# Segment sums of a state-space mixer: from per-head masked operands on GpSimd to running sums laid out by TensorE

**Profile.** How to read it: one execution, slowest core, us unless ns; L and a number is a source line. 1 busy time by engine, 2 the same in 40 slices (tenths; PEclk the granted TensorE clock), 3 DMA queues, 4 the chain that set the end, 5 groups by cost and what they waited for, 6 DMA issues and landing times.

```text
span 1913.5 us, 27821 instructions
## 1 busy us (share of the span) xinstructions
PE 1866.2 (98%) x10559; PEld 1628.5 (85%) x10559; DVE 1449.9 (76%) x1265; ACT 1170.8 (61%) x939; POOL 342.9 (18%) x275
## 2 busy tenths in 40 slices
PE   6999999999999999999999999999999999999997
PEld 6999878899999998878888888888888888888886
DVE  5775667755455675666798888989988898988887
ACT  4555554333335545544767777777777777777775
POOL 1047670000000058740290000000000000000020
PEclk9999999999999999999999999999999999999999
DMA  8444544355452444445599999999999999999994
GB/s 315 177 145 154 187 146 178 139 179 190 179 195 98 175 169 161 169 154 209 190 364 374 379 368 379 381 389 384 368 381 384 380 380 370 382 383 374 383 406 181
DMA packets 74258, 521.29 MB, mean 272 GB/s; under 512 B 8144, under 2 KB 8400, under 8 KB 13136
## 3 DMA queue, kind: packets, MB, share of 16 engines
q1 hardware_dynamic: 71280, 509.34, 70.2%
q0 software_dynamic: 2912, 11.01, 1.6%
HBM read 509.83 MB, written 10.49 MB: 272 GB/s over the span
## 4 chain that ended last, share of the span: by engine, by line
PE 78%; DVE 8%; POOL 6%; ACT 4%; issue 3%; DMA 1%; SPq 0%; ACTq 0%; DVEq 0%; POOLq 0%
PE psum L1317 75%; POOL proj_r L1245 3%; POOL proj_r L1246 3%; ACT weight_hi L395 2%; DVE weight_lo L662 2%; DVE scr L808 2%; PE psum L1757 1%; DMA weight_raw<-moe_w 1%; DVE weight_raw_r L695 1%; DVE scr L803 1%; ACT proj L463 1%; DVE proj_r L695 1%; DMA weight_raw<-mix_w 0%; DVE proj L686 0%; PE psum L1685 0%
## 5 line engine op out<-in xcount | busy, mean ns | idle before, releaser
L662 DVE TENSOR_TENSOR weight_lo<-weight_raw,weight_hi 128x2048 fp32r<-128x2048 f32 x141 | 324.5, 2303 | 236.3 <-ACT weight_hi L395 235.5
L1317 PE MATMUL psum<-h_hi,weight_hi 128*128 128x256 f32 x1248 | 359.1, 288 | 9.1 <-DVE h_lo L665 6.5
L395 ACT ACTIVATE weight_hi<-weight_raw 128x2048 fp32r<-128x2048 f32 x141 | 268.7, 1908 | 142.9 <-PE psum L1317 140.8
L1317 PE MATMUL psum<-h_lo,weight_hi 128*128 128x256 f32 x1248 | 355.6, 285 | 0.0
L1317 PE MATMUL psum<-h_hi,weight_lo 128*128 128x256 f32 x1248 | 355.4, 285 | 0.0
L1317 PE MATMUL psum<-weight_lo,y_hi 128*128 128x512 f32 x768 | 305.2, 397 | 2.5 <-DVE weight_raw_r L695 2.5
L1317 PE MATMUL psum<-weight_hi,y_hi 128*128 128x512 f32 x768 | 301.6, 393 | 2.4 <-DVE y_lo L665 1.8
L1317 PE MATMUL psum<-weight_hi,y_lo 128*128 128x512 f32 x768 | 299.2, 390 | 0.0
L1317 PE MATMUL psum<-weight_lo,y_lo 128*128 128x512 f32 x672 | 263.3, 392 | 0.0
L1317 PEld LDWEIGHTS psum<-h_hi,weight_hi 128*128 128x128 f32 x1248 | 242.0, 194 | 12.1 <-issue 6.9
L1317 PEld LDWEIGHTS psum<-h_lo,weight_hi 128*128 128x128 f32 x1248 | 242.2, 194 | 0.2
(11 more groups left out here) (306 smaller groups left out, 3211.3 us busy)
## 6 DMA issues: line engine op xcount, KB each, us to landing
proj<-moe_w SPq DMA_DIRECT2D x144, 1024.0 KB, 6.6
weight_raw<-moe_w SPq DMA_DIRECT2D x144, 1024.0 KB, 6.5
weight_raw<-mix_w SPq DMA_DIRECT2D x108, 1024.0 KB, 4.8
first_raw<-moe_w SPq DMA_DIRECT2D x48, 1024.0 KB, 6.7
weight_raw<-ff_w SPq DMA_DIRECT2D x33, 1024.0 KB, 4.7
made_rows<-zeros POOLq DMA_DIRECT2D x1, 4096.0 KB, 17.0
made_rows<-pool_tmp SPq DMA_DIRECT2D x8, 512.0 KB, 5.0
par<-par_in SPq DMA_DIRECT2D x2, 768.0 KB, 9.6
```

The lines of the kernel that those rows point to most:

```text
L395: A(hi[:, slot, :], raw[:, slot, :], ACT.Copy).then_inc(hi_done, 1)
L662: V.tensor_tensor(lo[:, slot, :], raw[:, slot, :], hi[:, slot, :].bitcast(f32), ALU.subtract).then_inc(lo_done, 1)
L1317: return nc.tensor.matmul(o, a, b_, start=start, stop=stop, skip_group_check=True, **k)
```

**Old kernel.**

| | before |
|---|---|
| median of 3 runs | 1914.26 us (1913.28 to 1915.39) |
| profiled execution | 1915.28 us, span 1913.5 us, mean granted clock 0.993 |
| TensorE busy | 1866.2 us, 98% of the span |
| VectorE busy | 1449.9 us, 76% |
| ScalarE busy | 1170.8 us, 61% |
| GpSimd busy | 342.9 us, 18% |

**Computes.**

```python
def segsum_exp(a):
    cs = jnp.cumsum(a, -1)
    diff = cs[..., :, None] - cs[..., None, :]
    l = a.shape[-1]
    mask = jnp.tril(jnp.ones((l, l), bool))
    return jnp.exp(jnp.where(mask, diff, -jnp.inf))
...
    da_cs = jnp.cumsum(da, -1)
    cb = jnp.einsum("bclgn,bcsgn->bcgls", cc, bc)
    scores = cb[:, :, :, None] * segsum_exp(da)
    y_diag = jnp.einsum("bcgkls,bcsgkp->bclgkp", scores, xdt)
```

**Change tried.** The running sums of the step sizes of all heads are made once for each layer, in a new stage `rows` after `conv4`: TensorE multiplies the steps with a triangle of ones, once as rows (48 x 256: sixteen heads, a zero block, the heads again) and once as columns. ACT copies the rows as float32r and VectorE puts the rounding remainder into the last sixteen. In `seg`, a selection of 48 x 128 lays a head's row on all partitions, VectorE subtracts a column and clamps at zero for the two diagonal tiles, and ACT adds a column as bias for the off-diagonal one. The writing of masked operands on GpSimd and their products are gone. The multiplication with `cb` takes three wide instructions for a group instead of eight.

```diff
-    ("xs_T", 1), ("xdt", 1), ("conv4", 1), ("conv5", 1), ("gelu", 1), ("conv6", 1), ("mean", 1), ("conv7", 1), ("var", 1),
+    ("xs_T", 1), ("xdt", 1), ("conv4", 1), ("rows", 0), ("conv5", 1), ("gelu", 1), ("conv6", 1), ("mean", 1), ("conv7", 1), ("var", 1),
...
-        da_hi, da_lo = (sb(n, [P, TT, HEADS], f32r) for n in ("da_hi", "da_lo"))
-        after_r, ones_r = (sb(n, [P, P], f32r) for n in ("after_r", "ones_r"))
+        da = sb("da", [P, TT, 3 * HEADS])
+        run_rows = sb("run_rows", [3 * HEADS, SEQ], f32r)
+        of_head = sb("of_head", [3 * HEADS, HEADS], f32r)
+        run_cols = sb("run_cols", [P, 3, HEADS])
+        ones_r = sb("ones_r", [P, P], f32r)
...
-        seg_in0 = proj_r[:, 30:34, :], proj_r[:, 8:12, :]
-        seg_in1 = tuple(tiles(flat(proj_r[:, n:n + 2, :]), P) for n in (34, 12))
...
                 elif kind == "seg":
-                    act.wait_ge(S["seg_done"], GROUPS * layer + g + 1)
-                    if layer or g:
-                        act.wait_ge(S["y_ps"], GROUPS * layer + g)
-                    A(flat(dec0), bank(4, 2), ACT.Exp)
-                    A(flat(dec1), bank(6), ACT.Exp).then_inc(S["dec_exp"], 1)
+                    n_before = 2 * (GROUPS * layer + g)
+                    act.wait_ge(S["clamped"], n_before + 1)
+                    for n in range(4):
+                        A(dec0[:, n, P:], bank(5)[:, n * P:(n + 1) * P], ACT.Exp, bias=run_cols[:, 2, 4 * g + n:4 * g + n + 1])
+                    A(flat(dec1), flat(dec1), ACT.Exp)
+                    act.wait_ge(S["clamped"], n_before + 2)
+                    A(dec0[:, :, 0:P], dec0[:, :, 0:P], ACT.Exp).then_inc(S["dec_exp"], 1)
+                elif kind == "rows":
+                    act.wait_ge(S["rows_ps"], layer + 1)
+                    A(run_rows[:], bank(4)[0:3 * HEADS, 0:SEQ], ACT.Copy).then_inc(S["rows_hi"], 1)
...
-                        last = V.scalar_tensor_tensor(small[:, 7, t, :], small[:, 6, t, :], -1.0, small[:, 0, 0, :], ALU.mult, ALU.mult)
-                    link(last)
-                    link(V.tensor_copy(da_hi[:], small[:, 7]))
-                    rest(da_lo[:], small[:, 7], da_hi[:], S["da_done"])
+                        for at in (0, 2 * HEADS):
+                            last = V.scalar_tensor_tensor(da[:, t, at:at + HEADS], small[:, 6, t, :], -1.0, small[:, 0, 0, :], ALU.mult, ALU.mult)
+                    last.then_inc(S["da_done"], 1)
...
+                elif kind == "seg":
+                    dve.wait_ge(S["seg_done"], GROUPS * layer + g + 1)
+                    for tile, to in ((1, dec1), (0, dec0[:, :, 0:P])):
+                        for n in range(4):
+                            last = V.tensor_scalar(to[:, n, :], bank(4 + tile)[:, n * P:(n + 1) * P],
+                                                   run_cols[:, tile, 4 * g + n:4 * g + n + 1], 0.0, ALU.add, ALU.min)
+                        last.then_inc(S["clamped"], 1)
                 elif kind == "score":
                     dve.wait_ge(S["dec_exp"], GROUPS * layer + g + 1)
                     dve.wait_ge(S["cb_done"], GROUPS * (layer + 1))
-                    for n in range(4):
-                        V.tensor_tensor(dec0[:, n, :], dec0[:, n, :], cb[:, g, 0:SEQ], ALU.mult)
-                        last = V.tensor_tensor(dec1[:, n, :], dec1[:, n, :], cb[:, g, SEQ:], ALU.mult)
+                    for to, at in ((dec0[:, :, 0:P], 0), (dec0[:, :, P:], P), (dec1, SEQ)):
+                        last = V.tensor_tensor(to, to, cb[:, g:g + 1, at:at + P].broadcast_to([P, 4, P]), ALU.mult)
                     last.then_inc(S["score_done"], 1)
+                elif kind == "rows":
+                    dve.wait_ge(S["rows_hi"], layer + 1)
+                    sums = bank(4)[:, SEQ:SEQ + 3 * HEADS].rearrange("p (t n) -> p t n", t=3)
+                    V.tensor_scalar(run_cols[:, 0:2, :], sums[:, 0:2, :], -1.0, None, ALU.mult)
+                    V.tensor_copy(run_cols[:, 2, :], sums[:, 2, :])
+                    V.tensor_tensor(run_rows[2 * HEADS:, :], bank(4)[2 * HEADS:3 * HEADS, 0:SEQ], run_rows[2 * HEADS:, :].bitcast(f32), ALU.subtract)\
+                        .then_inc(S["run_rows"], 1)
...
+                if layer == 0:
+                    V.memset(da[:, :, HEADS:2 * HEADS], 0.0)
+                    V.tensor_tensor(of_head[:], C_("ident")[0:3 * HEADS, 0:HEADS], C_("ident")[0:3 * HEADS, 2 * HEADS:3 * HEADS], ALU.add)
...
-                gp.wait_ge(S["da_done"], layer + 1)
-                gp.wait_ge(S["ya_lo"], layer + 1)
-                up_and_ones = C_("upto", 0, 2 * P)
-                for g in range(GROUPS):
-                    if g:
-                        gp.wait_ge(S["seg_done"], GROUPS * layer + g)
-                    for part, da in enumerate((da_hi, da_lo)):
-                        if g == 0 and part == 1:
-                            gp.wait_ge(S["cb_ps"], GROUPS * (layer + 1))
-                        for n in range(4):
-                            head = slice(4 * g + n, 4 * g + n + 1)
-                            G.tensor_scalar(seg_in0[part][:, n, :], up_and_ones, da[:, 0, head].bitcast(f32), None, ALU.mult)
-                            last = G.tensor_scalar(seg_in1[part][:, n, :], C_("upto"), da[:, 1, head].bitcast(f32), None, ALU.mult)
-                    last.then_inc(S["seg_in"], 1)
...
+                elif kind == "rows":
+
+                    pe.wait_ge(S["da_done"], layer + 1)
+                    pe.wait_ge(S["xdt_done"], TT * (layer + 1))
+                    for n in range(TT):
+                        mm(bank(4)[0:3 * HEADS, n * P:(n + 1) * P], da[:, n, :], C_("upto"), True, True)
+                    for n in range(TT):
+                        mm(bank(4)[:, SEQ + n * HEADS:SEQ + (n + 1) * HEADS], C_("upto"), da[:, n, 0:HEADS], True, True)
+                    mm(bank(4)[:, SEQ + 2 * HEADS:SEQ + 3 * HEADS], C_("after"), da[:, 0, 0:HEADS], True, True).then_inc(S["rows_ps"], 1)
                 elif kind == "seg":
-                    pe.wait_ge(S["seg_in"], GROUPS * layer + g + 1)
+                    pe.wait_ge(S["run_rows"], layer + 1)
                     pe.wait_ge(S["yd_f"], layer + 1)
                     pe.wait_ge(S["cb_done"], GROUPS * (layer + 1))
-
-                    for n in range(2):
-                        for part in range(2):
-                            mm(bank(4 + n), after_r[:], flat(seg_in0[part][:, 2 * n:2 * n + 2, :]), part == 0, False)
-                        for part in range(2):
-                            mm(tiles(bank(4 + n))[:, :, P:], ones_r[:], seg_in1[part][:, 2 * n:2 * n + 2, :], False, part == 1)
-                    for part in range(2):
-                        last = mm(bank(6), after_r[:], flat(seg_in1[part]), part == 0, part == 1)
+                    for n in range(4):
+                        for t in range(TT):
+                            last = mm(bank(4 + t)[:, n * P:(n + 1) * P], of_head[:, 4 * g + n:4 * g + n + 1].broadcast_to([3 * HEADS, P]),
+                                      run_rows[:, t * P:(t + 1) * P], True, True)
                     last.then_inc(S["seg_done"], 1)
                 elif kind == "y":
                     pe.wait_ge(S["score_done"], GROUPS * layer + g + 1)
```

More of the change, by code:

```diff
@@ L273, in trunk @@
             "ws_masked", "s_done", "pooled", "pool_out", "a_sc", "a_exp", "da_done", "masks_done", "dt_w", "dt_ln", "conv_acc", "conv_done",
-            "z_done", "xs_T", "xdt_done", "cb_ps", "cb_done", "seg_in", "seg_done", "dec_exp", "score_done", "y_ps",
+            "z_done", "xs_T", "xdt_done", "cb_ps", "cb_done", "rows_ps", "rows_hi", "run_rows", "seg_done", "clamped", "dec_exp", "score_done", "y_ps",
             "y_done", "yz_done", "yb_sq_added", "yb_sum", "yb_std", "yb_diag", "yb_rstd", "ya_f", "ya_hi", "ya_lo", "yc_f",
@@ L502, in _ @@
             act.wait_ge(con_loaded, 16)
-            A(after_r[:], C_("after"), ACT.Copy)
             A(ones_r[:], C_("ones"), ACT.Copy).then_inc(S["masks_done"], 1)
```

**Predicted.** TensorE was taken to bound the stretch, 98% busy. Shorter products gain 8.1 us and ended waits 1.9, less 2.4 for the running sums: net 7.6 us off 1914.3, so 1907 us, range 1901 to 1913.

**After the run.** The kernel needs nearly the same time, 0.23% less.

The kernel after takes 1909.29 us, the median of nine runs (1907.11 to 1909.9), against 1913.93 us for the kernel before in its nine. The ratio is 0.9977 (95% interval 0.9967 to 0.9987): 4.6 us less, between 2.5 and 6.3. The profiled execution took 1908.75 us, with a span of 1906.8 us and a mean granted clock of 0.993.

The account below looks back on a forecast made before the run.

Parts of the forecast that it names:

- the side and the size: Whole kernel: 1907 us, range 1901 to 1913; chances 0.68 faster, 0.25 within 0.2%, 0.07 slower.
- the wait: TensorE's six waits of about 0.3 us for GpSimd's masked operands in the mixer would go, saving 1.9 us.
- TensorE would come round 0.3 us earlier without GpSimd: In a mixer group GpSimd only just sets the pace; without it TensorE's round would start 0.3 us earlier.
- the products: In `seg`, eight 128-column products, about 0.95 us a group, replace products of 1.96 us; gain 8.1 us over eight groups.
- its own pace of 0.11 us: Weight loads of sixteen 128-column transposes took 1.73 us, 0.11 us each; taken as the pace of the new `seg` products.
- The fear that float32r at 128 columns runs at half the pace: New `seg` products might take 0.21 us each, leaving a gain of about 1 or 2 us; main road to no change.
- the running sums: New `rows` stage: five plain float32 products per layer on TensorE, costing 2.4 us for both layers.
- Ten passes: Estimate for the five float32 products of `rows` in each layer, at 0.12 us a pass.
- the longer chain: Between `seg` and `y`, clamp, exponential and multiplication get some 2 us longer; expected hidden, with little to spare.
- road to a slower kernel: Chain not hidden: TensorE waits about 2.2 us in each of eight groups, giving about 1924 us; chance of slower 0.07.
- a clamp: VectorE gains eight clamps per group, about 0.28 us each by its 128-column row, 2.2 us.

**Why the prediction was right, and where its terms were off.**

**Main cause.** The kernel became 4.6 us faster (1913.93 to 1909.29 us) because TensorE, which bounds the mixer, needs less time for each of the eight head groups. A group's round, from its first product to that of the next group, went from 20.51 to 19.29 us: 0.59 us because it no longer waits for GpSimd's masked operands, and 0.63 us because the products for the segment sums are shorter. The wait was measured alone: with GpSimd's writing cut to one group for each layer and the products unchanged, a round took 19.92 us and the kernel 1908.88 us. That time saved on the products comes back was shown too: with half of the old products left out and GpSimd unchanged, the stretches of the two layers that hold the groups were 7.3 us shorter in all, and the kernel took 1904.55 us. Part of the gain is given back by the new running sums, about 1.5 us in each layer.

**Right: what bounds, the side and the size.** The forecast was 1907 us, between 1901 and 1913, from TensorE's products and waits. The 141 us of work that left GpSimd were rightly not counted as gain.

**Mis-sized: the wait.** The forecast took 1.9 us, the recorded idle time of six waits. Three groups in each of two layers became 0.59 us faster each by it, 3.5 us. While TensorE waits, its weight load waits too, and that part of the loss is not in the product's idle time: the load's own idle time read 0.76 us, the product's 0.33, and the loss of 0.59 lay between them. The forecast's sentence that TensorE would come round 0.3 us earlier without GpSimd failed in the same way. The Trainium skill (TensorE: Matmul & The Clock Gate, section "Step-by-step: what each phase is for") says that the engine can pull weight loads ahead of products in flight; the trace agrees, with the load at 234.16 us beside a product that began at 234.15 where there was no wait.

**Mis-sized: the products.** The forecast took the old products at 1.96 us and the new at 0.95, a gain of 1.0 us in a group. The 0.95 did not follow from its own pace of 0.11 us, which gives 0.88 for eight. The new ones cost 1.24 us: they start 0.13 us apart, not 0.11, and TensorE loses some 0.1 us on either side. By the rounds without the wait (19.92 against 19.29 us) the old ones cost 0.63 us more, so about 1.87, and the timeline gives 1.88 between the weight products on either side; some 0.1 us of the 1.96 belonged to the wait. The gain is then 5.0 us over eight groups in place of 8.1. The fear that float32r at 128 columns runs at half the pace (0.21 us) did not come true: 0.13 us for 128 columns, 0.12 for the weight products of 256 columns.

**Mis-sized: the running sums.** Ten passes were put at 1.2 us in a layer; TensorE lost 1.43 us in the timeline, and its wait for VectorE at the layer normalisation grew from 1.98 to 2.10 us. With the stage left out the kernel took 1904.53 us, 4.8 us under the kernel after; about 3.0 of those are the stage, by the parts of the two layers that hold it, and about 1.5 a fall of the clock that its profiled execution did not have.

**The new sum.** 3.5 + 5.0 - 3.0 = 5.5 us, where the forecast had 7.6. The profiled execution of the kernel after was 5.0 us ahead at the end of the second mixer. The wait was put 1.6 us too low, the products' gain 3.1 us too high and the running sums' cost 0.6 us too low; that the first error took back part of the others was luck.

**Right: the longer chain is hidden.** The forecast's road to a slower kernel was a VectorE chain of clamp, exponential and multiplication that TensorE must wait for. TensorE has no such wait: the multiplications end 0.9 to 1.7 us before the products that need them, where the kernel before left 2.7 to 3.0. With the multiplication put back as eight instructions for each group, 0.34 us more of VectorE, the kernel took 1909.32 us, as without. That it would be hidden with little to spare was right. For a clamp the forecast read 0.28 us where its row has 0.30; eight of them summed to 2.25 us in a group, as it had expected (2.2).

**Left out: the clock.** TensorE waits 2 us for VectorE at the layer normalisation in each layer. In some executions the granted clock then falls to 1.2 GHz for a few us, which costs about 1.5 us. In layer 1 of the profiled executions this befell the kernel after and not the one before. In the six kernels profiled it followed all four of these waits where the stage of running sums was there (each 2.10 us), and four of the eight where it was not (1.98 to 2.00 us). Whether the change makes such a fall more frequent is not shown by so few, so the difference between 5.5 us by the sum and 4.6 us by the medians stays open; it lies within the interval of 2.5 to 6.3 us.

**What to carry to other kernels.**

Price the removal of an off-path engine's work by the wait that it ends on the bounding engine, and look there at the weight load's idle time as well as the product's: here the waits for GpSimd were worth 3.5 us, but those recorded for the products said 1.9. Then price new small products by count and not by columns: eight products of 128 columns took 1.24 us with the seams to their neighbours, where the forecast had 0.95. To judge a change of some 5 us in a long kernel, compare the rounds and stretches that it touches (20.51 against 19.92 and 19.29 us) beside the whole time, in which falls of the clock scatter by as much as a third of that.

**What the runs showed of the hardware.**

GpSimd's chain came out as long as TensorE's round because some of its writes took longer, and the rows point to VectorE as the reason. A write of 128 x 128 took 0.60 us by itself and 2.44 us when it met VectorE's subtraction of two tensors in the kernel before (timeline; no run took that subtraction away):

```profile
240.43 2.29 DVE L662 TENSOR_TENSOR weight_lo<-weight_raw,weight_hi 128x2048 fp32r<-128x2048 f32 x1 [4.39 <-ACT weight_hi L395]
...
241.00 2.44 POOL L1246 TENSOR_SCALAR proj_r<-con,da_hi 128x128 fp32r<-128x128 f32 x1
```

Three such meetings in one group (2.44, 2.72 and 2.71 us for writes that otherwise take 0.60, 0.93 and 0.60) cost 5.7 us of its 18 us. The Trainium skill (GPSIMD Engine Reference, section "1. Specifications") says that GpSimd shares its SBUF interfaces with VectorE and contends with VectorE instructions that have two SBUF inputs; these rows agree.

A wait of about 2 us on TensorE was followed by half the clock in some executions and by the full clock in others, with nearly the same work around it: in layer 1, 1.98 us without a fall in the kernel before, and 2.00 us with one where GpSimd wrote for one group only.
